# Squares' low part on VectorE behind the high part, and the diagonal mask added to the scores by PE, in a hybrid decoder block

### Which function is being tuned?

```python
u = rms_norm(h, g_attn);  z = u @ W_in           # swa q,k,v | diff q,k,v
qd = rms_norm(qd per 64-wide head);  kd likewise  # QK-norm, also for swa
# differential attention: 8 heads, two maps each, value width 128
sc = where(q_pos >= k_pos, q.k / 8 - slope * (q_pos - k_pos), -inf)
pr = softmax(sc);  attn = pr[map 0] - lam * pr[map 1];  od = attn @ v
yd = rms_norm(od) * 0.2
h = h + concat(ya, yd) @ W_out
h = h + SwiGLU(rms_norm(h));  h = h + sigmoid(rms_norm(h) @ W_g) * rms_norm(p @ W_p)
```

### What does the change do?

For chunks of weights 8 and up, DVE forms the low part itself, right after the high part, instead of POOL; a new semaphore `s_lov` counts it, and `wait_ss` for these chunks is 2800 in place of 4300. For score blocks on the diagonal, PE adds the mask to the scores by a second matmul into the first 128 columns of the same bank (identity as weights, a table of 0 and -30000 as data), and DVE's multiplication and its semaphore are gone.

```diff
-        wait_ss = 4300
+        wait_ss = 4300 if wi < 8 else 2800
...
+        s_lo, s_lov = sem("s_lo"), sem("s_lov")
+        lo_done = lambda ch: (s_lo, ch + 1) if ch < DVE_CASTS else (s_lov, ch - DVE_CASTS + 1)
...
-                        w.wait_ge(s_lo, ch + 1)
+                        w.wait_ge(*lo_done(ch))
                         pe.matmul(ps[b], lhsT=blk_b[:], rhs=hi[ch % 2], start=True, stop=False)
...
-                        pe.matmul(ps[b][:, 0:N], lhsT=dk[h % 2][m][:, j * 128:j * 128 + 128], rhs=dq[h % 2][m][:, q0:q0 + N],
-                                  start=True, stop=True).then_inc(s_sc, 1)
+                        mm = pe.matmul(ps[b][:, 0:N], lhsT=dk[h % 2][m][:, j * 128:j * 128 + 128], rhs=dq[h % 2][m][:, q0:q0 + N],
+                                       start=True, stop=j < 4 * c, skip_group_check=True)
+                        if j >= 4 * c:
+                            w.wait_ge(d_cb, 16)
+                            mm = pe.matmul(ps[b][:, 0:128], lhsT=ident, rhs=maskb, start=False, stop=True, skip_group_check=True)
+                        mm.then_inc(s_sc, 1)
...
-                        if j >= 4 * c:
-                            w.wait_ge(s_mask, (h * 4 + c) * 8 + m * 4 + j - 4 * c + 1)
-                        else:
-                            w.wait_ge(s_exp, i + 1)
+                        w.wait_ge(s_exp, i + 1)
...
                         dve.tensor_copy(out=hi[ch % 2], in_=sqn[ch % 2]).then_inc(s_hiv, 1)
+                        w.wait_ge(s_hiv, ch - DVE_CASTS + 1)
+                        dve.tensor_tensor(out=lo[ch % 2], in0=sqn[ch % 2], in1=hi[ch % 2], op=ALU.subtract).then_inc(s_lov, 1)
...
-                    elif kind == 'score':
-                        i, h, c, m, j, b = p[1:]
-                        if j >= 4 * c:
-                            e = ebuf[i % 6][:, 0:128]
-                            w.wait_ge(d_cb, 16)
-                            w.wait_ge(s_exp, i + 1)
-                            dve.tensor_tensor(out=e, in0=e, in1=maskb, op=ALU.mult).then_inc(s_mask, 1)
...
-                    elif kind == 'split':
+                    elif kind == 'split' and p[1] < DVE_CASTS:
                         ch = p[1]
-                        w.wait_ge(s_hia if ch < DVE_CASTS else s_hiv, ch + 1 if ch < DVE_CASTS else ch - DVE_CASTS + 1)
+                        w.wait_ge(s_hia, ch + 1)
                         w.wait_ge(s_ss, ch - 1)
                         pool.tensor_tensor(out=lo[ch % 2], in0=sqn[ch % 2], in1=hi[ch % 2], op=ALU.subtract).then_inc(s_lo, 1)
...
-    tb_c = np.concatenate([np.where(q - k >= 0, 1.0, 0.0), np.eye(128)], axis=1).astype(np.float32)
+    tb_c = np.concatenate([np.where(q - k >= 0, 0.0, NEG), np.eye(128)], axis=1).astype(np.float32)
```

More of the change, by code:

```diff
@@ L541, in build_nc @@
         s_xln, s_rtx, s_norm = sem("s_xln"), sem("s_rtx"), sem("s_norm")
-        s_mm, s_sq, s_hia, s_hiv, s_lo = sem("s_mm"), sem("s_sq"), sem("s_hia"), sem("s_hiv"), sem("s_lo")
+        s_mm, s_sq, s_hia, s_hiv = sem("s_mm"), sem("s_sq"), sem("s_hia"), sem("s_hiv")
+        s_lo, s_lov = sem("s_lo"), sem("s_lov")
+        lo_done = lambda ch: (s_lo, ch + 1) if ch < DVE_CASTS else (s_lov, ch - DVE_CASTS + 1)
         s_ss, s_ln, s_rt, s_fin = sem("s_ss"), sem("s_ln"), sem("s_rt"), sem("s_fin")
         s_vm, s_vout = sem("s_vm"), sem("s_vout")
-        s_sc, s_add, s_exp, s_mask, s_val = sem("s_sc"), sem("s_add"), sem("s_exp"), sem("s_mask"), sem("s_val")
+        s_sc, s_add, s_exp, s_val = sem("s_sc"), sem("s_add"), sem("s_exp"), sem("s_val")
         s_den, s_rec, s_oev = sem("s_den"), sem("s_rec"), sem("s_oev")
@@ L903, in steps @@
                         w.wait_ge(s_mm, ch + 1)
-                        w.wait_ge(s_lo, ch - 1)
+                        if ch >= 2:
+                            w.wait_ge(*lo_done(ch - 2))
                         act.activation(out=sqn[ch % 2], in_=ps[QK[ch][3]], func=AF.Square).then_inc(s_sq, 1)
```

### What did one profiled run look like?

The page is one execution under the profiler, slowest core; times in us unless marked ns, Lnnn a source line. Parts: engine busy times, 40 slices in busy tenths (PEclk is TensorE's granted clock), DMA queues, the critical chain, the costliest instruction groups (busy, mean ns, idle before and its releaser), DMA issues.

```text
span 3206.2 us, 49057 instructions; the slowest of 8 cores (3189.9 to 3206.2 us)
## 1 busy us (share of the span) xinstructions
PE 3028.9 (94%) x16529; PEld 1505.5 (47%) x16844; DVE 1570.2 (49%) x2631; ACT 1063.3 (33%) x1904; POOL 742.0 (23%) x660
## 2 busy tenths in 40 slices
PE   5888899999988999999999999999999999999998
PEld 2445555555545444444444444444444444444443
DVE  6777655555564114766666222156665640002454
ACT  4676666666665222122222111122222211112111
POOL 3512211111110331122222121122222221121333
PEclk9999999999999999999999999999999999999999
DMA  7321111110133778644454689744544447777763
GB/s 209 92 59 36 42 22 34 22 33 9 45 80 121 200 184 196 128 91 87 85 92 84 149 170 194 163 88 87 92 82 90 90 90 150 150 148 155 210 165 99
DMA packets 86370, 346.25 MB, mean 108 GB/s; under 512 B 9104, under 2 KB 17552, under 8 KB 70128
## 3 DMA queue, kind: packets, MB, share of 16 engines
q0 software_dynamic: 28768, 177.68, 32.4%
q1 hardware_dynamic: 57360, 165.42, 16.6%
HBM read 455.72 MB, written 64.49 MB: 162 GB/s over the span
## 4 chain that ended last, share of the span: by engine, by line
PE 83%; DVE 6%; issue 4%; ACT 3%; DMA 2%; SPq 1%; POOL 0%; DVEq 0%; ACTq 0%; another core or an unknown queue 0%; POOLq 0%
PE psall L786 31%; PE psall L828 18%; PE psall L734 7%; PE psall L600 7%; PE psall L848 6%; PE psall L684 3%; PE psall L666 3%; PE psall L766 3%; PE psall L620 2%; DMA arena<-xT 1%; DVE arena L1089 1%; PE psall L866 1%; DMA arena<-w_down 1%; ACT arena L937 1%; SPq L1676 1%
## 5 line engine op out<-in xcount | busy, mean ns | idle before, releaser
L786 PE MATMUL psall<-arena 128*128 128x512 bf16 x4500 | 988.1, 379 | 9.3 <-DVE arena L1244 4.5
L786 PEld LDWEIGHTS psall<-arena 128*128 128x128 bf16 x4592 | 449.6, 98 | 547.6 <-issue 7.1
L828 PE MATMUL psall<-arena 128*128 128x512 bf16 x2760 | 607.0, 380 | 6.8 <-DMA arena<-w_down 3.8
L600 PE MATMUL psall<-arena 128*128 128x512 bf16 x1534 | 460.3, 383 | 12.3 <-DVE arena L1089 8.6
L828 PEld LDWEIGHTS psall<-arena 128*128 128x128 bf16 x2816 | 275.9, 98 | 337.5 <-issue 6.6
L937 ACT ACTIVATE arena<-psall 128x512 bf16<-128x512 f32 (+3 forms) x640 | 316.0, 533 | 182.9 <-PE psall L666 142.4
L982 ACT ACTIVATE arena<-psall 128x512 f32<-128x512 f32 x246 | 146.9, 597 | 669.4 <-PE psall L786 665.8
L1333 DVE TENSOR_TENSOR arena<-psall,arena 128x512 f32<-128x512 f32 x64 | 41.2, 686 | 519.6 <-PE psall L828 519.6
L684 PE MATMUL psall<-arena 128*128 128x129 bf16 x2176 | 226.1, 221 | 25.6 <-DVE arena L1156 22.8
L1393 POOL TENSOR_TENSOR arena<-arena 128x512 bf16<-128x512 f32 x100 | 119.6, 1196 | 553.6 <-DVE arena L1096 386.5
L848 PE MATMUL psall<-arena 128*128 128x512 bf16 x1004 | 226.4, 381 | 6.5 <-DMA arena<-vbuf 5.5
(11 more groups left out here) (162 smaller groups left out, 3220.7 us busy)
## 6 DMA issues: line engine op xcount, KB each, us to landing
arena<-hbuf SPq DMA_DIRECT2D x96, 512.0 KB, 9.6
arena<-w_gate POOLq DMA_DIRECT2D x44, 1024.0 KB, 8.0
arena<-w_up POOLq DMA_DIRECT2D x44, 1024.0 KB, 8.0
arena<-w_down POOLq DMA_DIRECT2D x64, 704.0 KB, 8.4
hbuf<-arena SPq DMA_DIRECT2D x64, 512.0 KB, 8.4
arena<-w_in POOLq DMA_DIRECT2D x17, 1024.0 KB, 8.4
arena<-xT SPq DMA_DIRECT2D x16, 1024.0 KB, 10.1
arena<-xT SPq DMA_DIRECT2D x32, 512.0 KB, 6.8
```

Source lines behind the costliest of these rows:

```text
L600: mm = pe.matmul(ps[b], lhsT=wB[wi % 3][:, k, c0:c0 + 128], rhs=uT[:, k, tc * 512:tc * 512 + 512], start=k == 0, stop=k == 15)
L786: mm = pe.matmul(ps[bank], lhsT=weights[:, k0 + k, c0:c0 + 128], rhs=u[:, k, :], start=first and k == 0, stop=done and k == 7, skip_group_ ...
L828: mm = pe.matmul(ps[bb[t]], lhsT=wd[q % 3][:, f % 22, :], rhs=aT[:, f, t * 512:t * 512 + 512], start=f == 0, stop=f == NF - 1)
```

### How long did it take before?

| | before |
|---|---|
| time, median of 3 runs (lowest to highest) | 3665.64 us (3213.24 to 3697.77) |
| the profiled execution: time, span of its slowest core | 3208.72 us, 3206.2 us |
| spans of the 8 cores in it | 3189.9 to 3206.2 us |
| mean granted clock of the cores in it | 0.990 to 0.993 |
| PE busy (matmul), weight load | 3028.9 us (94%), 1505.5 us (47%) |
| DVE, ACT, POOL busy | 1570.2 us (49%), 1063.3 us (33%), 742.0 us (23%) |
| chain that ended last | PE 83%, DVE 6%, issue 4%, ACT 3%, DMA 2% |

### What was predicted before the run?

The prediction took PE to bound the kernel where the change acts. Masks +26.6, mask waits -18 and low part -4 made about +4 us on 3208.72 us, so it forecast 3212 us, range 3190 to 3235.

### Faster or slower?

Change in run time: -0.86%.

| | before | after |
|---|---|---|
| the profiled execution: time, span of its slowest core | 3208.72 us, 3206.2 us | 3181.45 us, 3179.9 us |
| median of 4 runs (lowest to highest) | 3439.44 us (3209.11 to 3697.77) | 3184.57 us (3181.45 to 3230.66) |
| ratio after to before, 95% interval | | 0.9914 (0.9885 to 0.9943) |
| spans of the 8 cores in the profiled execution | 3189.9 to 3206.2 us | 3164.2 to 3179.9 us |

Some executions of either kernel are lengthened by a lower clock on one die, which is what the median of before shows; the ratio leaves them out. By it the change takes 0.86% off, some 28 us of 3210; the forecast was 3212 us, in a range from 3190.

What follows compares the result with a forecast made beforehand.

Steps and rivals of the forecast that it cites:

- no change beyond 2%: Whole kernel: the time was to stay within 2% of before, chance 0.93; faster 0.03, slower 0.04.
- That PE bounds the stage: Differential attention: PE is busy 132.9 of 140 us, so only its own work and remaining waits count.
- The price of a mask matmul: Diagonal score blocks: 256 added mask matmuls at 0.104 us of PE each add about 26.6 us.
- The waits taken back: Value matmuls: of 22.8 us that PE stood behind DVE's mask multiplication, 18 us come back.
- DVE's freed time is worth nothing: DVE: 55.5 us of masks go, 39 us of subtractions come; with slack, freed time gains nothing by itself.
- 4 us back from the quicker low part: Sums of squares: of 7.8 us that PE waited for POOL's low part, 4 us come back and no more.
- The strongest way to the other side: Mask matmuls cost their whole 0.221 us, 56.6 us in all, nothing taken back: about 3265 us.

### Why was the prediction wrong?

The kernel became faster by 0.86% (ratio 0.9914, interval 0.9885 to 0.9943), where the forecast was 4 us slower, 3212 us in a range from 3190; the median after is 3184.57 us. That no change beyond 2% came was forecast rightly, but not by a sum that held. The main cause: DVE's 256 mask multiplications left its in-order queue, where they waited for exponentials and held up other work that PE needed. In the stage, the differential attention from its first score matmul to its last value matmul, PE's lost time (from one matmul's start to the next, less the step that its columns take undisturbed) fell from 79.7 to 40.8 us, against 14.2 us of new mask matmuls; the stage went from 638.4 to 613.6 us. With the mask on PE alone, and everything else as before, the kernel took 0.9917 of the time before and the stage 612.4 us; with DVE's low part and the nearer sums alone, and the mask still on DVE, it took 1.0012 and 643.2 us.

- **That PE bounds the stage, and that only its own work and its waits count:** right. The undisturbed steps of its matmuls are 558.7 of the 638.4 us before and 572.8 of the 613.6 us after, and all that the change gained is PE's lost time.
- **The price of a mask matmul, 0.104 us, 26.6 us in all:** this step failed. It was the busy time of the value matmuls over their count, and that busy time has the tail of each pipelined group in it: four of them are recorded with 0.39 us, but the next matmul starts 0.23 us after the first. From start to start a mask matmul costs 0.055 us, 14.2 us in all; with the mask added a second time the stage grew by 8.5 us, as waits got shorter by the rest, where the price of 0.104 us would make 26.6 us. The Trainium skill (TensorE: Matmul & The Clock Gate, "Back-to-back issue gap") gives about 56 ns for an isolated matmul of 128 columns, and about 81 ns in a stream with weight loads; this trace shows 0.055 us with a weight load before each one, so it agrees with the first figure and not with the second.
- **The waits taken back, 18 of the 22.8 us that PE stood behind the mask, the rest to end with the exponential:** this step failed as well, and by more. Lost time before value matmuls fell by 29.8 us (37.7 to 7.9), before scores by 9.2 us and before other matmuls by 8.7 us; stops that ended with an exponential were 3.0 us after. The 22.8 us were too small for two reasons. The idle time in the view begins only where the matmul before is recorded as ended, 0.16 us later than PE could have started the next (0.38 less 0.216 us for 512 columns), so short waits don't show and long ones look shorter. And masks in DVE's order also delayed DVE's other work: with the mask on PE alone, lost time before scores fell by 3.4 us and before other matmuls by 6.7 us, and none of it stands in the 22.8. That it was the order, and less the mask's own time, the stops before value matmuls show: before the change 14.8 us of them ended with the emptying of the value bank and 13.8 us with a mask that DVE began late, but 5.9 us with a mask that began as soon as its exponential had ended. At one turn between the maps the reciprocal that starts the emptying of the bank began 1.99 us after the last value matmul before the change, and 0.70 us after. When POOL multiplied by the mask, in 0.426 us in place of DVE's 0.225 us, the stage was still 17.8 us shorter than with the same kernel's mask on DVE.
- **DVE's freed time is worth nothing, since it had slack:** right of its busy time, and that was the trap, for DVE's order was thereby put at nothing. From 365 to 1015 us on core 0 DVE was busy 373.6 us before and 357.3 us after; with the mask on PE alone it was 331.9 us, and the stage took 612.4 us against 613.6 us after. What was worth much is that DVE no longer waited for exponentials ahead of other work. The Trainium skill (PSUM — Partial Sum Buffer, "Engine vs sequencer instructions") calls the queues of ScalarE, VectorE and GpSimdE strict FIFO; the trace agrees, with DVE idle for 1.97 us while the reciprocal, whose input was ready after the first part of that time, stood behind a mask.
- **4 us back from the quicker low part, with the sums 1.5 us nearer:** wrong in sign. Lost time before the sums of squares rose by 8.8 us (7.1 to 15.9). The quicker low part by itself did what was forecast: with the mask on PE and the sums at 4300, lost time there was 6.7 us with POOL's low part and 2.9 us with DVE's. It was the nearer place that turned it round, from 2.9 to 15.9 us, as DVE was at times late. But it settled nothing: with `wait_ss` back at 4300 the stage stayed at 614.6 us, as PE then waited before scores and value matmuls. Why it stays the same was not separated further.
- **The strongest way to the other side, 56.6 us of masks (0.221 us each) with nothing taken back:** did not come about; a mask matmul is recorded with 0.221 us, but the next one starts 0.055 us after it.

By terms: forecast +26.6 - 18 - 4 = +4.6 us (put down as about +4); measured in the stage +14.2 for the masks, +8.8 before the sums, -47.7 for all other lost time, together -24.7 us. The ratio gives some 28 us for the whole kernel; the 3 us between lie within its interval.

### What carries over to other kernels?

Price an added matmul by the time from one start to the next in the timeline, not by busy time over count, and read PE's losses the same way. A small operation on an engine that is half idle can still cost much if it stands in an in-order queue and waits there for a third engine: ask what stands behind it, not how long it takes. Here 256 operations of 0.23 us on DVE were dearer than 256 more matmuls on PE, the engine that bounds the kernel: with the mask moved and nothing else changed PE lost 40.2 us less (79.7 to 39.5), and the added matmuls cost it 14.2 us.

### What did the runs show of the hardware?

A weight load of 0.098 us before a matmul of 128 columns did not show in the step: the next matmul started 0.055 us later, also where four pairs of a load and a matmul (of 129 columns) followed each other in 0.23 us.

Once, after the change, PE stood still for long before a sum of squares. The timeline (core 0; on core 3 the wait is 4.46 us as well):

```profile
927.34 0.69 DVE L1103 TENSOR_TENSOR arena<-arena 128x512 bf16<-128x512 f32 x1
...
928.18 0.58 PE L612 MATMUL psall<-arena,blk_b 128*128 128x512 bf16 x1 [4.46 <-DVE arena L1103]
...
928.55 0.63 PE L613 MATMUL psall<-arena,blk_b 128*128 128x512 bf16 x1
```

The two matmuls behind the 4.46 us are recorded with 0.58 and 0.63 us in place of 0.38, and the granted clock of that stretch fell. The windows after (core 3; us, then busy time and count of PE, weight loads, DVE, ACT and POOL, granted clock, DMA share, GB/s):

```profile
890.00:910.00 20.00, 19.67 (x176) 12.24 (x174) 11.37 (x18) 17.52 (x36) 0.00 (x0) 1.00 0.02 8
910.00:930.00 20.00, 14.83 (x117) 8.62 (x114) 8.09 (x14) 12.20 (x25) 0.53 (x1) 0.88 0.31 75
930.00:950.00 20.00, 17.80 (x158) 12.95 (x159) 12.40 (x23) 12.40 (x29) 0.00 (x0) 0.87 0.99 291
```

The granted clock is 0.88 and 0.87 of full speed there, a mean of stretches at 2.4 and at 1.2 GHz. Before the change the same kind of drop is there a little later (same core and columns):

```profile
930.00:950.00 20.00, 15.32 (x123) 8.72 (x122) 9.31 (x21) 13.87 (x29) 2.83 (x3) 0.97 0.29 110
950.00:970.00 20.00, 15.94 (x131) 11.07 (x130) 13.21 (x33) 10.65 (x26) 0.00 (x0) 0.78 1.00 284
```

What is missing to the full clock makes 5.0 us in both kernels (20 us x 0.12 and 0.13 after, 0.03 and 0.22 before), so the clock does not explain the difference between them.
